# A decoder trunk's HGRN2 samples: mixer output taken from the old states in column strips, new states formed beside the chain

## The diff under test

The samples' output no longer comes from the new states. VectorE forms q f (`qf`) and q k (`qk`); TensorE multiplies the old states by strips of 32 columns of `qf`, so that each strip's rows hold q f of one sample and head times S; ScalarE copies those rows, and products with columns of `picks` turn the wanted rows into columns; a product of ones with `qk` gives q.k, VectorE multiplies it by v and adds. The spread of v (now `transpose` of the same operands), its scaling and the new states still run for all 8 samples, but the spreads of samples 0 and 1 stand ahead of the mean of squares in TensorE's order, 2 to 5 between the modulation projections, and 6 and 7 behind the first chunk of the output projection. ScalarE's and VectorE's work on them is moved likewise; VectorE's first feed-forward split in layer 0 moves behind the first residual chunk. The transpose of `outc` comes earlier.

```diff
@@ views and semaphores @@
+        orow = ar[:, W4:W4 + 1024].rearrange("p (r n) -> p r n", r=2)
+        qk = ar[:, W4 + 1024:W4 + 1024 + H * NS]
+        vqk = ar[:, W4 + 1024 + H * NS:W4 + 1024 + 2 * H * NS]
+        qf = yflat[:, 2048:2048 + H * (NS - 1) + STRIP]
...
@@ -843,44 +851,63 @@
                     mm(b[:, w + P:w + T], vtok[:, 0, h, :], ATx[:, h, :], start=True, stop=False)
                     last = mm(b[:, w + P:w + T], vtok[:, 1, h, :], AT[:, 1, h, :], start=False, stop=True)
                 last.then_inc(s_op, 1)
+                pe.wait_ge(s_S, 16 * (l + 1))
+                pe.wait_ge(s_qf, l + 1)
+                pe.wait_ge(s_rs, 3 * l + 2)
+                for r in range(2):
+                    for k in range(4):
+                        b = 4 * r + k
+                        last = mm(ps[2 + r][k * STRIP:(k + 1) * STRIP, :], qf[:, H * b:H * b + STRIP],
+                                  S[:, H * b:H * (b + 1), :].rearrange("p h e -> p (h e)"), start=True, stop=True)
+                    last.then_inc(s_sr, 1)
                 pe.wait_ge(s_keT, l + 1)
                 for h in range(H):
                     for t in range(2):
                         last = mm(ps[5][:, h * P:(h + 1) * P], keT[:, t, h, :], vtok[:, t, h, :],
                                   start=(t == 0), stop=(t == 1))
                 last.then_inc(s_sf, 1)
-
-                pe.wait_ge(s_rs, 3 * l + 2)
-                for b in range(NS + 2):
-                    if b < NS:
-                        if b >= 2:
-                            pe.wait_ge(s_vk, NS * l + b - 1)
-                        for h in range(H):
-                            last = mm(ps[2 + b % 2][:, h * P:(h + 1) * P],
-                                      IB[:, h, T + b:T + b + 1].broadcast_to([P, P]), ident[:],
-                                      start=True, stop=True)
-                        last.then_inc(s_vb, 1)
-                    if b >= 2:
-                        pe.wait_ge(s_vbd, NS * l + b - 1)
-                        for h in range(H):
-                            c = h * NS + b - 2
-                            last = mm(ps[4][:, c:c + 1], S[:, (b - 2) * H + h, :],
-                                      QB[:, h, T + b - 2:T + b - 1], start=True, stop=True)
+                pe.wait_ge(s_oc, l + 1)
+                nc.tensor.transpose(ps[4][0:80, 0:P], outc[:, :], ident[:]).then_inc(s_ocp, 1)
+                for r in range(2):
+                    pe.wait_ge(s_sre, 2 * l + r + 1)
+                    if r == 0:
+                        mm(ps[2][:, 32:32 + H * NS], ones[:, :], qk, start=True, stop=True)
+                    for h in range(H):
+                        last = mm(ps[2][:, 8 * h + 4 * r:8 * h + 4 * r + 4], orow[:, r, h * P:(h + 1) * P],
+                                  picks[:, :].rearrange("p (s c) -> p c s", c=COND)[:, h, :], start=True, stop=True)
                 last.then_inc(s_osp, 1)
-                for g in AT_SQUARES[l]:
-                    project_four(g)
+
+                def spread_v(b):
+
+                    if b == 0:
+                        pe.wait_ge(s_sfs, l + 1)
+                    elif b == 1:
+                        pe.wait_ge(s_or, l + 1)
+                    else:
+                        pe.wait_ge(s_vk, NS * l + b - 1)
+                    for h in range(H):
+                        ins = nc.tensor.transpose(ps[5 - b % 2][:, h * P:(h + 1) * P],
+                                                  IB[:, h, T + b:T + b + 1].broadcast_to([P, P]), ident[:])
+                    ins.then_inc(s_vb, 1)
+
+                spread_v(0)
+                spread_v(1)
                 pe.wait_ge(s_os, l + 1)
                 for h in range(H):
                     last = mm(ps[h][:, 0:N], mean[P][:], yT[:, AC + h, :], start=True, stop=True)
                 last.then_inc(s_oms, 1)
                 for g in AT_SQUARES[l]:
+                    project_four(g)
+                spread_v(2)
+                spread_v(3)
+                for g in AT_SQUARES[l]:
                     turn_four(g)
                 for g in AT_ROOTS[l]:
                     project_four(g)
+                spread_v(4)
+                for g in AT_ROOTS[l]:
                     turn_four(g)
-
-                pe.wait_ge(s_oc, l + 1)
-                nc.tensor.transpose(ps[4][0:80, 0:P], outc[:, :], ident[:]).then_inc(s_ocp, 1)
+                spread_v(5)
 
                 pe.wait_ge(s_y, l + 1)
                 for g in range(4):
@@ -894,7 +921,11 @@
                                       start=(k == 0), stop=(k == KC - 1))
                         if m == 0:
                             last.then_inc(s_wp, 1)
+                            if g == 0:
+                                spread_v(6)
+                                spread_v(7)
                     last.then_inc(used, 1)
+                pe.wait_ge(s_vk, NS * (l + 1))
                 mean_square(2 * l + 1)
                 if l == 0:
                     for g in BEFORE_FFN:
@@ -1279,41 +1310,49 @@
                 A(keT[:, 1], ps[5][:, :].rearrange("p (h e) -> p h e", h=H), ACT.Copy).then_inc(s_keT, 1)
                 act_.wait_ge(s_u, U * (l + 1))
                 A(oT[:, :, :], GB, ACT.Tanh, scale=0.5).then_inc(s_tgb, 1)
+                act_.wait_ge(s_oc, l + 1)
+                for r in range(2):
+                    act_.wait_ge(s_sr, 2 * l + r + 1)
+                    A(orow[:, r], ps[2 + r][:, :], ACT.Copy).then_inc(s_sre, 1)
                 act_.wait_ge(s_sf, l + 1)
                 A(sfin, ps[5][:, :], ACT.Copy).then_inc(s_sfs, 1)
-                act_.wait_ge(s_sfs, l + 1)
-                act_.dma_start(o["new_S_prompt"][l, 0].rearrange("h d e -> d h e"),
-                               sfin.rearrange("p (h e) -> p h e", h=H)).then_inc(s_st, 16)
+                act_.wait_ge(s_ocp, l + 1)
+                A(outr[l][:, :], ps[4][0:80, 0:P], ACT.Copy).then_inc(s_or, 1)
                 act_.wait_ge(s_op, l + 1)
-                for b in range(NS):
+                act_.wait_ge(s_gb, l + 1)
+                A(oT[:, 0:2, 0:T], ps[0][:, :].rearrange("p (h t) -> p h t", h=2), ACT.Copy)
+                ch(A(oT[:, 2:4, 0:T], ps[1][:, :].rearrange("p (h t) -> p h t", h=2), ACT.Copy))
+
+                def scale_v(b):
                     act_.wait_ge(s_vb, NS * l + b + 1)
                     if b >= 2:
                         act_.wait_ge(s_vbd, NS * l + b - 1)
                     for h in range(H):
-                        ins = A(vbk[b % 2][:, h, :], ps[2 + b % 2][:, h * P:(h + 1) * P], ACT.Copy,
+                        ins = A(vbk[b % 2][:, h, :], ps[5 - b % 2][:, h * P:(h + 1) * P], ACT.Copy,
                                 scale=FB[:, h, T + b:T + b + 1])
                     ins.then_inc(s_vk, 1)
-                    if b == 0:
-                        act_.wait_ge(s_gb, l + 1)
-                        A(oT[:, 0:2, 0:T], ps[0][:, :].rearrange("p (h t) -> p h t", h=2), ACT.Copy)
-                        A(oT[:, 2:4, 0:T], ps[1][:, :].rearrange("p (h t) -> p h t", h=2), ACT.Copy)
                     if b % 2 and b > 1:
                         store_states(l, b // 2 - 1)
-                act_.wait_ge(s_osp, l + 1)
-                ch(A(oT[:, :, T:N], ps[4][:, 0:H * NS].rearrange("p (h b) -> p h b", h=H), ACT.Copy))
+
+                act_.wait_ge(s_osd, l + 1)
                 A(yT[:, AC:, :], oT[:, :, :], ACT.Square).then_inc(s_os, 1)
-                copy_rows(AT_SQUARES[l])
-                act_.wait_ge(s_vbd, NS * (l + 1))
-                store_states(l, NS // 2 - 1)
+                scale_v(0)
+                act_.wait_ge(s_sfs, l + 1)
+                act_.dma_start(o["new_S_prompt"][l, 0].rearrange("h d e -> d h e"),
+                               sfin.rearrange("p (h e) -> p h e", h=H)).then_inc(s_st, 16)
                 nc.scalar.preload_act_table_set(LN_EXP)
                 act_.wait_ge(s_oms, l + 1)
                 for h in range(H):
                     ch(A(LN_OUT(h), ps[h][:, 0:N], ACT.Ln, bias=eps[:, 0:1]))
                 A(ar[:, 0:W4], ar[:, 0:W4], ACT.Exp, scale=-0.5).then_inc(s_ors, 1)
+                copy_rows(AT_SQUARES[l])
+                for b in range(1, 4):
+                    scale_v(b)
                 copy_rows(AT_ROOTS[l])
-
-                act_.wait_ge(s_ocp, l + 1)
-                A(outr[l][:, :], ps[4][0:80, 0:P], ACT.Copy).then_inc(s_or, 1)
+                for b in range(4, NS):
+                    scale_v(b)
+                act_.wait_ge(s_vbd, NS * (l + 1))
+                store_states(l, NS // 2 - 1)
                 if l:
                     vector_stores(l)
                 if l == 0:
@@ -1823,6 +1862,9 @@
                 take(LEVELS)
                 dve.wait_ge(s_kx, l + 1)
                 tt(ke, ke, FB[:, :, 0:T], ALU.mult).then_inc(s_ke, 1)
+                V.memset(qf[:, H * NS:], 0.0)
+                tt(qf[:, 0:H * NS].rearrange("p (b h) -> p h b", h=H), QB[:, :, T:N], fs, ALU.mult)
```

(29 more changed lines are left out.)

## The computation

```python
b_last = bcum[:, :, -1:, :]
S_new = jnp.exp(b_last[:, :, 0, :])[..., None] * S + jnp.einsum(
    'bhsd,bhse->bhde', kc * jnp.exp(b_last - bcum), vc)          # f * S + k v^T
o_inter = jnp.einsum('bhcd,bhde->bhce', qc * jnp.exp(bcum), S)   # (q f) S
...
o = rmsnorm(o, hg_norm_g[l].reshape(HG_HEADS, HG_DV)) * jax.nn.silu(gb)
y = jnp.concatenate([yA, yB], axis=-1).astype(dt) @ w_out[l]
```

## Baseline

| quantity | value |
|---|---|
| time, median of 3 runs | 1451.05 us (1449.33 to 1453.83) |
| the profiled execution's own time | 1450.97 us |
| its span | 1449.2 us |
| PE busy | 1400.0 us (97%) |
| DVE busy | 1038.6 us (72%) |
| ACT busy | 828.0 us (57%) |
| chain that ended last, share of PE | 84% |
| DMA, mean over the span | 292 GB/s |

### One profiled run, no edit

The page is one execution under the profiler, slowest core; times in us unless marked ns, Lnnn a source line. Parts: engine busy times, 40 slices in busy tenths (PEclk is TensorE's granted clock), DMA queues, the critical chain, the costliest instruction groups (busy, mean ns, idle before and its releaser), DMA issues.

```text
span 1449.2 us, 20931 instructions
## 1 busy us (share of the span) xinstructions
PE 1400.0 (97%) x8031; PEld 1186.4 (82%) x8031; DVE 1038.6 (72%) x1226; ACT 828.0 (57%) x862; POOL 59.9 (4%) x72
## 2 busy tenths in 40 slices
PE   8999999999999999998999999999999999999986
PEld 4888878999988889786888888888888888888765
DVE  3488335455444883249988888888888888888997
ACT  3344433444423444245777777777777777777765
POOL 1000000000000000003010000000000000000120
PEclk9999999999999998799999999999999999999998
DMA  9986686967569832456989999999999999999990
GB/s 295 336 278 214 211 258 193 284 205 242 169 200 318 275 104 66 129 192 224 341 279 397 388 374 397 371 375 396 352 395 392 354 393 357 394 388 370 399 362 30
DMA packets 264009, 423.74 MB, mean 292 GB/s; under 512 B 10353, under 2 KB 152377, under 8 KB 263938
## 3 DMA queue, kind: packets, MB, share of 16 engines
q1 hardware_dynamic: 243712, 397.22, 78.1%
q10 hardware_dynamic: 17810, 17.03, 3.5%
q0 software_dynamic: 2416, 8.52, 1.5%
HBM read 408.93 MB, written 13.88 MB: 292 GB/s over the span
## 4 chain that ended last, share of the span: by engine, by line
PE 84%; DVE 7%; ACT 3%; DMA 2%; SPq 2%; issue 2%; POOL 0%; DVEq 0%; ACTq 0%
PE ps L905 20%; PE ps L907 20%; PE ps L906 20%; PE ps L792 7%; PE ps L893 4%; PE ps L676 2%; PE ps L744 2%; PE ps L1061 1%; PE ps L867 1%; SPq L416 1%; DMA y_rows_back<-y_rows_hbm,lot_indices 1%; PE ps L771 1%; PE ps L859 1%; DVE uT L1685 1%; DMA ring<-in_w_in 1%
## 5 line engine op out<-in xcount | busy, mean ns | idle before, releaser
L1936 DVE TENSOR_TENSOR slab_lo<-ring,slab_hi 128x2048 fp32r<-128x2048 f32 x264 | 605.0, 2297 | 79.5 <-ACT slab_hi L1457 77.3
L1457 ACT CAST slab_hi<-ring 128x2048 fp32r<-128x2048 f32 x261 | 497.8, 1908 | 137.0 <-PE ps L907 136.7
L905 PE MATMUL ps<-slab_hi,tokens_hi 128*128 128x512 f32 (+1 forms) x768 | 292.0, 380 | 9.0 <-DVE slab_lo L1936 7.2
L907 PE MATMUL ps<-slab_hi,tokens_lo 128*128 128x512 f32 (+1 forms) x768 | 287.8, 375 | 0.0
L906 PE MATMUL ps<-slab_lo,tokens_hi 128*128 128x512 f32 (+1 forms) x768 | 286.3, 373 | 0.0
L905 PEld LDWEIGHTS ps<-slab_hi,tokens_hi 128*128 128x128 f32 x768 | 144.8, 189 | 35.4 <-DVE slab_lo L1936 9.5
L907 PEld LDWEIGHTS ps<-slab_hi,tokens_lo 128*128 128x128 f32 x768 | 144.7, 188 | 27.0
L906 PEld LDWEIGHTS ps<-slab_lo,tokens_hi 128*128 128x128 f32 x768 | 144.9, 189 | 25.2
L792 PE MATMUL ps<-hT,ring 128*128 128x264 f32 x704 | 161.2, 387 | 0.0
L792 PEld LDWEIGHTS ps<-hT,ring 128*128 128x128 f32 x704 | 132.7, 191 | 22.2 <-issue 0.8
L1884 DVE TENSOR_TENSOR slab_lo<-ring,slab_hi 128x2048 fp32r<-128x2048 f32 (+1 forms) x34 | 75.8, 2229 | 96.5 <-ACT slab_hi L1367 96.5
(11 more groups left out here) (406 smaller groups left out, 1797.2 us busy)
## 6 DMA issues: line engine op xcount, KB each, us to landing
ring<-in_moe_w SPq DMA_DIRECT2D x264, 1024.0 KB, 13.3
ring<-in_mod_w SPq DMA_DIRECT2D x48, 1024.0 KB, 8.8
ring<-in_ffn_w SPq DMA_DIRECT2D x30, 1024.0 KB, 6.0
ring<-in_w_in SPq DMA_DIRECT2D x24, 1024.0 KB, 11.0
ring<-in_w_out SPq DMA_DIRECT2D x8, 1024.0 KB, 6.5
out_new_S_sample<-S ACTq DMA_DIRECT2D x8, 512.0 KB, 2.9
y_rows_hbm<-y_rows ACTq DMA_DIRECT2D x7, 512.0 KB, 6.5
y_rows_hbm<-zero_rows ACTq DMA_DIRECT2D x1, 3072.0 KB, 18.0
```

The source lines that it names most:

```text
L905: mm(out, x, w, start=start, stop=False)
L907: return mm(out, xl, w, start=False, stop=stop)
L1457: cp(wH[t % 3][:, :], w).then_inc(s_hi, 1)
L1936: tt(wL[t % 3][:, :], w, wH[t % 3][:, :].bitcast(fp32), ALU.subtract).then_inc(s_lo, 1)
```

## A guess before measuring

The prediction took TensorE's queue to bound layer 0's stage, and spreads and a projection awaiting ScalarE's scalings to set layer 1's end; 5.5 plus 10.3 us is 15.8 us, taking 1451 to about 1435 us, range 1429 to 1446.

## On the chip

Run time went down by 1.4%.

The changed kernel takes 1431.72 us (median of 4 runs, 1428.84 to 1433.82), the kernel before, timed beside it, 1452.44 us (1449.33 to 1455.19). The ratio is 0.9855 with a 95% interval of 0.9831 to 0.9880: 1.45% faster, about 21 us. The profiled execution has a span of 1431.0 us against 1449.2 us.

The account below looks back on a forecast made before the run.

Parts of the forecast that it names:

- the half clock: Layer 1's old stage: half of it ran at a granted clock of 0.50; no gain of its own was given.
- Layer 0: 5.5 us forecast: Layer 0's stage: TensorE's queue stays the bound; 8.2 us of products out less 2.7 us brought in.
- the price of the spreads: Both stages: the spreads of v stay, at 8.8 us of TensorE for eight samples.
- Work brought in: 2.7 us forecast: TensorE's queue: eight strip products, say 1.5 us, and nine tiny products, about 1.2 us.
- Given back in the output projection: 2.2 us a layer forecast: Output projection: two of eight spreads move behind its first chunk and cost 2.2 us there.
- Layer 1: 10.3 us forecast: Layer 1's stage: output projection can start near 586, 12.5 us earlier, less the 2.2 us given back.
- The picture: Layer 1: mixer's chain ends some 17 us in; spreads and one projection ahead of the output projection end near 586.
- The sum arrives at the end: After the stages: what follows is bound by TensorE, so the whole 15.8 us shows in the kernel's time.
- VectorE's and ScalarE's moved work: Output projection: last states and first feed-forward split fit in its slack, about 29 us of products.
- The other side: Output projections: waits lower the clock to 1.2 GHz; one wholly at half speed costs some 29 us; slower had chance 0.04.

## Looking back

### Why the prediction came out right, and which of its steps missed

The forecast was 1435 us, faster with a chance of 0.87; measured were 1431.72 us against 1452.44, inside the range of 1429 to 1446. The direction and the place of the gain were right, and so was the mechanism: work leaves TensorE's queue, and the samples' turns leave the chain. The gain was forecast too small, 15.8 us against 20.7, and single terms missed in both directions.

**The main cause.** Before the change the eight samples' turns stood on the chain ahead of the squares, and TensorE's queue bound them: a product of a new state by q and a spread, 0.79 + 1.00 us a sample in layer 0. The change takes the 64 products of each layer out of that queue (7.4 us of it in layer 0) and lets the turns that are left run beside the chain. Each half was tried alone. With the output taken from the old states but all eight turns left ahead of the squares, the kernel was 5 us faster (ratio 0.9963): ScalarE and VectorE, 1.15 us each for a sample, set the pace of the turns, which still took 11.1 us of the chain. With the turns beside the chain but the products still in TensorE's queue, the ratio was 0.9976, 3.5 us: stage and projection grew by 7.1 and 6.6 us over the changed kernel. Both halves gave 21 us (0.9855). Both trials also carry the strips and the small products, 3.8 us of TensorE in each layer, which the kernel before did not have. With these 7.5 us set apart, each half is worth 11 to 13 us and both together 28 us, an estimate from the medians and the strips' pieces on the chain. So much of what makes each alone look small is that it pays the whole price for half of the gain. A kernel with the strips and neither half was not run, so how exactly the halves add up is not shown.

**Part of the gain in layer 1 is clock.** In the kernel before, TensorE was granted half its clock (0.51, the 1.2 GHz level) from 570 to 594 us, after a stretch of spreads and one-column products. With those products made 32 columns wide, and besides only a second bank for their results, a wait for it and a copy in two parts, the clock stayed at 1.00 through layer 1's turns, the stage fell from 36.5 to 29.4 us and the kernel ran at 0.9962 of the time before. The prediction had seen the half clock and didn't price it apart. How much of the changed kernel's gain in layer 1 is clock was not measured by itself. After the change the half clock is shorter: in the profiled execution the mean of squares in layer 0 ran with it (3.45 us against 1.84 at full clock), and in layer 1 the one modulation projection (5.75 us against 3.59 in layer 0), behind 4 us in which TensorE had nothing to do.

**Layer 0: 5.5 us forecast, 8.3 us measured.** The forecast kept TensorE's queue as the bound, took 8.2 us of products out, put 2.7 us of new work in and left the price of the spreads as it was. That the queue is the bound was right. TensorE's busy time in the stage, before and after (start:end, length, then PE busy):

```profile
167.02:198.37 31.35, 28.70 (x289) 23.44 (x288) 14.51 (x45) 17.60 (x47) 0.00 (x0) 0.95 0.72 231
```

```profile
169.04:191.49 22.45, 20.67 (x221) 14.29 (x221) 10.10 (x29) 14.89 (x36) 0.00 (x0) 0.92 0.81 258
```

With the output projection, TensorE's busy time fell by 7.4 us and its idle time by 0.9 us. The mis-sized term is the spreads: the diff makes them transposes, with half the records, and all eight took 4.0 us of TensorE's time where they had taken 7.9. Against this 3.9 us, which the sum lacked, the products gave 7.4 us instead of 8.2 and the new work cost 1.1 us more than forecast; the clock's effects on the mean of squares (1.5 us longer) and on one modulation projection (1.3 us shorter) nearly cancel. What the cheaper spreads are worth in the time is less sure: with the spreads as products again, stage and projection of layer 0 were only 0.8 us longer, as TensorE then idled 1.3 us less and the mean of squares ran at full clock, 1.6 us shorter.

**Work brought in: 2.7 us forecast, 3.8 us measured.** The strips were forecast at 1.2 to 1.5 us for eight products of 512 columns, from 64 records of 256 columns in 4.92 us. Each strip product shows as two records, so there were 16, and they took 1.85 us; 64 records of 256 columns take 3.6 us at full clock, and half the columns 1.8 us. The small products, 18 records, took 0.14 and 1.78 us where 1.2 was forecast, about 0.11 us a record. That isn't the price of their four columns: eight products of the new states took 0.79 us with one column and 0.81 us with 32.

**Given back in the output projection: 2.2 us a layer forecast, 0.6 us measured** (28.76 us to 29.37). The forecast took the price of a spread as a product with the identity, 8 records and 1.0 us a sample. As transposes, two of them cost 0.87 us. That saving is small in the whole: with the spreads as products again the changed kernel still ran at 0.9873 of the time before, not distinguished from 0.9855, with 0.8 and 1.2 us more in the two layers.

**Layer 1: 10.3 us forecast, 13.2 us measured.** The forecast put the start of the output projection 24 us after the stage's start; measured were 22.6 us. That and the 1.6 us less given back are the difference. The picture was right: the gated output is ready first (15.6 us after the start; 17 was forecast), and then the spreads and the projection that stand ahead in TensorE's order set the start.

**The sum arrives at the end: right.** By the profiles the two stages with their projections gave 21.5 us and the span 18.2 us. The rest came ahead of the first stage (2.0 us later), between the stages (0.1 us) and behind the second (1.3 us). VectorE's and ScalarE's moved work fits in the output projection: its chain is TensorE's alone, 24.94 us without a break.

**The other side, an output projection at half clock and 1464 us, did not come.** The clock fell ahead of the projections in both layers and was back at 1.00 when they began.

### What to carry to other kernels

When a loop passes one item between three engines, its pace has more than one bound; taking work from one engine alone moves the time into waits for the others, and taking the loop off the chain alone leaves the work in the queue. Price both together, and set apart what the new way costs by itself, since a trial of either half pays for it in full. A wait for another engine on the chain of waits needn't be idle time of the first: in layer 0's old stage the chain had 13.9 us outside TensorE, and TensorE was idle for 2.7 us. Where an output can be had from the old state, the state update can go beside the chain.

### What the runs showed of the hardware

The granted clock differs between executions of one kernel, with nothing changed: over 13 executions of the kernel before, from a mean of 0.986 in 1442.68 us to 0.975 in 1457.57 us. Two kernels with the same code up to the mean of squares in layer 0 had it at 0.57 (3.45 us, the changed kernel) and at 1.00 (2.05 us, the changed kernel with 64 one-column products a layer put back into TensorE's queue behind that mean).

As a transpose a sample's spread took 0.46 to 0.65 us at full clock (4 records), as a product with the identity 0.97 to 1.16 us (8 records). The kernel before with transposes alone ran layer 0's turns at a granted clock of 0.57 (171 to 195 us) where it had 1.00 (168 to 184 us) with products, and ended no faster (1.0024); its ten executions had a median granted clock of 0.974 against 0.976. The transposes and the idle time that they leave are not told apart by these runs.

The Trainium skill, "TensorE: Matmul & The Clock Gate", Part 4 (PE-mode transpose), says that the full clock does not engage in transpose mode. Layer 0 of the kernel before with transposes alone agrees in direction. The traces don't show it as a strict rule: the changed kernel's first transposes ran inside a stretch at 1.00 (169 to 176 us), and in the kernel with the products put back the clock was 1.00 from 180 to 202 us with transposes among them. Nor is it the whole of the matter, as layer 1 of the kernel before, with products and no transposes among its turns, had 0.51.

TensorE can be busy without a pause and have half the clock: in layer 1 of the kernel before it was busy for 22.60 of the 24 us from 570 to 594 us, at 0.51, with one-column products among the spreads. With the products 32 columns wide the turns there ran at 1.00.

Four strips of 32 columns run side by side: 16 records of 512 columns took 1.85 us on the chain. In the output projection a record of 264 columns over the whole array takes 0.223 us (24.94 us for 112), by which 16 of 512 columns would take about 6.9 us, an estimate; the strips were 3.7 times as fast. The Trainium skill, "TensorEngine Tiling (Array Packing)", Tiling Modes, lists 128x32 as four tiles; the trace agrees.
